# Forgetting attention: decays of past keys taken relative to a block's first query, biases made a block ahead, gate passes spread over tiles

**Profiler page.** One profiled execution on the slowest core, in us unless ns is written; L12 is line 12 of the kernel. 1 busy time (PEld: TensorE's weight loads), 2 busy tenths in 40 slices (PEclk: granted clock), 3 DMA queues, 4 the chain that ended last, 5 costly groups with the idle time before them and its releaser, 6 DMA issues.

```text
span 3458.3 us, 54793 instructions; the slowest of 8 cores (3434.4 to 3458.3 us)
## 1 busy us (share of the span) xinstructions
PE 3329.8 (96%) x18998; PEld 1643.9 (48%) x18998; DVE 1198.0 (35%) x1989; ACT 915.5 (26%) x1571; POOL 860.8 (25%) x1045
## 2 busy tenths in 40 slices
PE   7899999999998999999999999999999999999997
PEld 4555555555544444444444444455544444444443
DVE  0476666667676222222211111111112232111465
ACT  1355555455554111111111111111113331111111
POOL 2233333333334222222200000222221113322233
PEclk9999999999999999999999999999999999999999
DMA  9634333433331313131224443866662115665643
GB/s 166 122 74 81 73 81 70 81 70 71 73 66 33 49 25 49 25 49 25 46 58 104 109 92 81 167 152 141 154 144 48 25 25 126 137 144 140 206 151 118
DMA packets 151702, 315.80 MB, mean 91 GB/s; under 512 B 32112, under 2 KB 57328, under 8 KB 146940
## 3 DMA queue, kind: packets, MB, share of 16 engines
q0 software_dynamic: 39232, 134.54, 24.5%
q1 hardware_dynamic: 112200, 177.76, 17.0%
HBM read 351.46 MB, written 95.32 MB: 129 GB/s over the span
## 4 chain that ended last, share of the span: by engine, by line
PE 88%; DMA 4%; issue 2%; DVE 2%; ACT 2%; POOL 1%; POOLq 0%; ACTq 0%; DVEq 0%; SPq 0%
PE bank L146 88%; DMA m_scr<-mt 1%; DMA xT<-xTp 1%; DMA fv_p<-v 1%; ACT ge L163 1%; DVE st L181 1%; DVE acc L173 1%; POOL aC L173 0%; ACT pt L163 0%; POOL pt L169 0%; DMA wcb<-wcM 0%; ACT k L168 0%; ACT rl L163 0%; POOL mt L173 0%; POOL pt L705 0%
## 5 line engine op out<-in xcount | busy, mean ns | idle before, releaser
L146 PE MATMUL bank<-xT,wcb 128*128 128x512 bf16 (+1 forms) x3840 | 728.2, 343 | 7.1 <-DMA wcb<-wcM 6.5
L146 PE MATMUL bank<-xT,cwb 128*128 128x512 bf16 (+1 forms) x3840 | 702.5, 343 | 8.9 <-DVE us L173 8.1
L146 PE MATMUL bank<-xT,wkqg 128*128 128x512 bf16 (+1 forms) x2880 | 608.3, 348 | 8.7 <-DMA wkqg<-wkqg 5.0
L146 PEld LDWEIGHTS bank<-xT,wcb 128*128 128x128 bf16 x3840 | 327.1, 98 | 370.3 <-issue 13.5
L146 PEld LDWEIGHTS bank<-xT,cwb 128*128 128x128 bf16 x3840 | 325.1, 98 | 373.4 <-issue 16.4
L173 DVE TENSOR_TENSOR mt<-bank,gt 128x512 f32<-128x512 f32 (+1 forms) x240 | 143.5, 598 | 1032.5 <-PE bank L146 883.5
L163 ACT ACTIVATE pt<-st,ncc 128x512 bf16<-128x512 f32 (+4 forms) x492 | 314.8, 647 | 427.0 <-DVE st L181 352.0
L163 ACT ACTIVATE gt<-bank,bm 128x512 f32<-128x512 f32 (+1 forms) x240 | 147.0, 612 | 969.0 <-PE bank L146 965.0
L146 PEld LDWEIGHTS bank<-xT,wkqg 128*128 128x128 bf16 x2880 | 245.4, 99 | 274.1 <-issue 35.2
L181 DVE SCALAR_TENSOR_TENSOR st<-bank,cq 128x512 f32<-128x512 f32 x480 | 291.3, 608 | 201.0 <-PE bank L146 172.9
L173 DVE TENSOR_TENSOR acc<-acc,pt 128x512 f32<-128x512 f32 (+3 forms) x396 | 260.7, 658 | 0.9 <-POOL pt L705 0.4
(11 more groups left out here) (137 smaller groups left out, 2543.8 us busy)
## 6 DMA issues: line engine op xcount, KB each, us to landing
m_scr<-mt SPq DMA_DIRECT2D x128, 256.0 KB, 2.2
pv<-m_scr SPq DMA_DIRECT2D x128, 256.0 KB, 5.5
cwb<-wc POOLq DMA_DIRECT2D x12, 2048.0 KB, 16.8
wkqg<-wkqg POOLq DMA_DIRECT2D x11, 1536.0 KB, 15.1
mw<-wm POOLq DMA_DIRECT2D x16, 1024.0 KB, 13.9
x<-xp SPq DMA_DIRECT2D x16, 1024.0 KB, 7.2
y_p<-rr SPq DMA_DIRECT2D x16, 1024.0 KB, 4.8
wcb<-wcC POOLq DMA_DIRECT2D x16, 896.0 KB, 10.8
```

Of the source, the lines that this page charges most:

```text
L146: return lambda e: e.matmul(out, lhsT=lhsT, rhs=rhs, start=start, stop=stop)
```

**Timings so far.**

| | us |
|---|---|
| median of three executions (3447.4 to 3559.09) | 3447.69 |
| the profiled execution | 3459.89 |
| its span on the slowest core (core 4) | 3458.3 |
| TensorE busy in the span | 3329.8 (96%) |
| VectorE / ScalarE / GpSimd busy | 1198.0 / 915.5 / 860.8 |
| VectorE `st` from scores and `cq`, 480 tiles | 291.3 |
| VectorE sums into `acc`, 396 | 260.7 |
| ScalarE `pt` from `st`, 492 | 314.8 |

**Computes.**

```python
# D_MODEL 2048, SEQ 2048, 12 heads x 128, 64 sample queries on 1024 cached keys
z = einsum('btd,dn->btn', x, w_in)               # q, k, v, f, gates, conv inputs
logf = log_sigmoid(f + fox_bf)
cum = cumsum(logf)                                # per head, over time
s = einsum('bqhd,bkhd->bhqk', q, k) * Dh**-0.5
s = s + cum[q] - cum[k]                           # forgetting decay, causal mask
p = softmax(where(k_pos <= q_pos, s, -1e30))
o_fox = einsum('bhqk,bkhd->bqhd', p, v)
y_fox = (o_fox * silu(g_fox)) @ w_fox_out
# conv branch: b_gate * conv3(c_gate * h_in); memory branch: 4 heads x 256 on 256 tokens
m = g1 * y_fox + g2 * y_conv + g3 * y_mem         # g = sigmoid(x @ w_merge + b)
y = layernorm(DN_ALPHA * x + m @ w_o) * ln_g + ln_b
```

**Modification.** For a tile whose keys lie wholly before the query block, ScalarE reads the scores from PSUM and takes the exponential with the decay from the key to the block's first query as bias. Each block accumulates these tiles and its four diagonal tiles in two banks; a factor `fq`, the decay from the first query to each query, multiplies the sum and the output of the former before the latter are added. VectorE's pass stays on the diagonal tiles. The biases are made after the same block of the head before. The sample block goes the same way, with eight small exponentials. The ScalarE passes of the SiLU gate and of the reciprocal are put into different tiles; the high part of `acc` is cast on VectorE and not on GpSimd. Blocks 3 and 2 change places, scores run four tiles ahead, and `pt` has nine buffers for seven. The convolution's 64-column groups are put between those of 512 columns. The last LayerNorm chunk is worked and stored in four quarters, and the first value weights have a row pitch of 288 elements for 268.

```diff
+    held = set()
     def nextbank():
-        b = (0, 1, 7)[pj[0] % 3]
-        pj[0] += 1
-        return b
+        while True:
+            b = (0, 1, 7)[pj[0] % 3]
+            pj[0] += 1
+            if b not in held:
+                return b
...
         S.add(ACT, COPY(gr[s][:, 0:tn], banks[bk][:, 0:tn]), reads=[bankr[bk]], writes=[r_gr[s]])
-        S.add(ACT, ACTF(ge[s][:, 0:tn], ge[s][:, 0:tn], AF.Ln, bias=1.0), reads=[r_ge[s]], writes=[r_ge[s]])
-        S.add(ACT, ACTF(ge[s][:, 0:tn], ge[s][:, 0:tn], AF.Exp, scale=-1.0), reads=[r_ge[s]], writes=[r_ge[s]])
-        S.add(POOL, TT(dst, gr[s][:, 0:tn], ge[s][:, 0:tn], ALU.mult), reads=[r_ge[s], r_gr[s]], writes=[rdst])
+
+        def log1p():
+            S.add(ACT, ACTF(ge[s][:, 0:tn], ge[s][:, 0:tn], AF.Ln, bias=1.0), reads=[r_ge[s]], writes=[r_ge[s]])
+
+        def gate():
+            S.add(ACT, ACTF(ge[s][:, 0:tn], ge[s][:, 0:tn], AF.Exp, scale=-1.0), reads=[r_ge[s]], writes=[r_ge[s]])
+            S.add(POOL, TT(dst, gr[s][:, 0:tn], ge[s][:, 0:tn], ALU.mult), reads=[r_ge[s], r_gr[s]], writes=[rdst])
+        if now[0] is None:
+            log1p()
+            gate()
+        else:
+            later.append((now[0] + 1, log1p))
+            later.append((now[0] + 2, gate))
...
-    NST, NPT = 3, 7
+    NST, NPT = 2, 9
...
-        for tb in range(4):
-            n = 4 * tb + 4
-            for kc in range(n):
-                if tb == 2 and kc == 5:
-                    tiles.append((h, 4, 0, False, False))
-                    tiles.append((h, 4, 1, False, True))
-                tiles.append((h, tb, kc, kc == 0, kc == n - 1))
+        dg = lambda tb: [(h, tb, kc) for kc in range(4 * tb, 4 * tb + 4)]
+        of = lambda tb: [(h, tb, kc) for kc in range(4 * tb)]
+        one, late = of(1) + dg(1), [(h, 4, 0), (h, 4, 1)]
+        tiles += dg(0) + (one + late if h == 0 else late + one) + of(3) + dg(3) + of(2) + dg(2)
...
+    def make_bias(h, tb):
+        p = h % 2
+        if tb == 0:
+            return
+        c0, n, k0 = NB0[tb], (4 * tb if tb < 4 else 8), (0 if tb < 4 else 16)
+        ref, rr = (cq[:, tb * 512:tb * 512 + 1], r_cq[tb]) if tb < 4 else (cqs[p][:, 0:1], r_cqs[p])
+        S.add(POOL, TS(nb[p][:, c0:c0 + n], ncc[:, k0:k0 + n, h:h + 1].rearrange("p a b -> p (a b)"), ref, ALU.add),
+              reads=[rr, r_ncc], writes=[r_nb[p][tb]])
+        c = 4 * p + tb - 1
+        S.add(POOL, TS(nr[:, c:c + 1], ref, -1.0, ALU.mult), reads=[rr], writes=[r_nr[p][tb]])
+
     def issue_S(i):
-        h, tb, kc, first, last = tiles[i]
+        h, tb, kc = tiles[i]
         sb_ = 2 + take("s", 2)
-        st = take("st", NST)
         p = take_pt(i)
         slots[i] = p
         k = kT[h % 2]
         if tb < 4:
-            z = (4 * h + tb) % 5
+            z = (4 * h + POS[tb]) % 5
             assert qown[z] == (h, tb)
             t0 = tb * 512
             diag = kc >= 4 * tb
             n0 = (kc - 4 * tb) * 128 if diag else 0
             S.add(PE, MM(banks[sb_][:, n0:512], k[:, kc * 128:(kc + 1) * 128], qT[z][:, n0:512], True, True),
                   reads=[r_kT[h % 2][kc // 4], r_qT[z]], writes=[bankr[sb_]])
-            S.add(DVE, STT(stmp[st][:, n0:512], banks[sb_][:, n0:512], SCALE, cq[:, t0 + n0:t0 + 512], ALU.mult, ALU.add),
-                  reads=[bankr[sb_], r_cq[tb]], writes=[r_st[st]])
-            S.add(ACT, ACTF(pt[p][:, n0:512], stmp[st][:, n0:512], AF.Exp, bias=ncc[:, kc, h:h + 1]),
-                  reads=[r_st[st], r_ncc], writes=[r_pt[p]])
             if diag:
+                st = take("st", NST)
+                S.add(DVE, STT(stmp[st][:, n0:512], banks[sb_][:, n0:512], SCALE, cq[:, t0 + n0:t0 + 512], ALU.mult, ALU.add),
+                      reads=[bankr[sb_], r_cq[tb]], writes=[r_st[st]])
+                S.add(ACT, ACTF(pt[p][:, n0:512], stmp[st][:, n0:512], AF.Exp, bias=ncc[:, kc, h:h + 1]),
+                      reads=[r_st[st], r_ncc], writes=[r_pt[p]])
...
+            else:
+                c = NB0[tb] + kc
+                S.add(ACT, ACTF(pt[p][:], banks[sb_][:], AF.Exp, bias=nb[h % 2][:, c:c + 1], scale=SCALE),
+                      reads=[bankr[sb_], r_nb[h % 2][tb]], writes=[r_pt[p]])
         elif kc == 0:
             for c in range(8):
                 S.add(PE, MM(banks[sb_][:, c * NS:(c + 1) * NS], kcT[:, c * 128:(c + 1) * 128], qs[h % 2][:], True, True),
                       reads=[r_kc, r_qs[h % 2]], writes=[bankr[sb_]])
-            S.add(DVE, STT(stmp[st][:], banks[sb_][:], SCALE, csd[:].rearrange("p a b -> p (a b)"), ALU.mult, ALU.add),
-                  reads=[bankr[sb_], r_csd], writes=[r_st[st]])
-            S.add(ACT, ACTF(pt[p][:], stmp[st][:], AF.Exp), reads=[r_st[st]], writes=[r_pt[p]])
+            for c in range(8):
+                S.add(ACT, ACTF(pt[p][:, c * NS:(c + 1) * NS], banks[sb_][:, c * NS:(c + 1) * NS], AF.Exp,
+                                bias=nb[h % 2][:, 24 + c:25 + c], scale=SCALE),
+                      reads=[bankr[sb_], r_nb[h % 2][4]], writes=[r_pt[p]])
...
+    def make_decay(h, tb):
+        src, rs, out, ro = (cq[:, tb * 512:(tb + 1) * 512], r_cq[tb], fq, r_fq) if tb < 4 else (cqs[h % 2][:], r_cqs[h % 2], fs, r_fs)
+        c = 4 * (h % 2) + tb - 1
+        S.add(ACT, ACTF(out[:], src, AF.Exp, bias=nr[:, c:c + 1]), reads=[rs, r_nr[h % 2][tb]], writes=[ro])
...
+    def next_decays(i, h, tb):
+        if h + 1 < H:
+            load_cq(h + 1, tb)
+            later.append((i + 8, lambda: make_bias(h + 1, tb)))
...
+            part = 0 if kc < 4 * tb else 1
+            if kc == 0 or kc == 4 * tb:
+                obank[(h, tb, part)] = 4 + take("o", 3)
+            Ob = obank[(h, tb, part)]
...
+            if kc == 4 * tb - 2:
+                assert fown[0] is None
+                fown[0] = (h, tb)
+                make_decay(h, tb)
+            if kc == 4 * tb - 1:
+                S.add(DVE, TT(A[:], A[:], fq[:], ALU.mult), reads=[rA, r_fq], writes=[rA])
             if last:
                 hi, lo = take_pt((i, 0)), take_pt((i, 1))
-                S.add(POOL, COPY(pt[hi][:], A[:]), reads=[rA], writes=[r_pt[hi]])
+                S.add(DVE, COPY(pt[hi][:], A[:]), reads=[rA], writes=[r_pt[hi]])
 
                 def s1():
                     S.add(DVE, TT(pt[lo][:], A[:], pt[hi][:], ALU.subtract), reads=[rA, r_pt[hi]], writes=[r_pt[lo]])
 
                 def s2():
                     assert pown[hi] == (i, 0) and pown[lo] == (i, 1)
+                    assert rown[0] is None
+                    rown[0] = (h, tb)
                     lb = 2 + take("s", 2)
                     S.add(PE, MM(banks[lb][:], onesb[:, :], pt[hi][:], True, False), reads=[r_pt[hi], r_const], writes=[bankr[lb]])
                     S.add(PE, MM(banks[lb][:], onesb[:, :], pt[lo][:], False, True), reads=[r_pt[lo], r_const], writes=[bankr[lb]])
-                    row_recip(rl[:], banks[lb][:], lb)
-                later.append((i + 2, s1))
+                    S.add(ACT, ACTF(rl[:], banks[lb][:], AF.Ln), reads=[bankr[lb]], writes=[r_rl])
+
+                def s2b():
+                    S.add(ACT, ACTF(rl[:], rl[:], AF.Exp, scale=-1.0), reads=[r_rl], writes=[r_rl])
+
+                def s3():
+                    assert rown[0] == (h, tb)
+                    rown[0] = None
+                    if tb == 0:
+                        finish_block(h, tb, rl[:], r_rl, banks[Ob][:], [bankr[Ob]], 512)
+                        return
+                    Of = obank[(h, tb, 0)]
+                    assert fown[0] == (h, tb)
+                    fown[0] = None
+                    S.add(DVE, TT(fq[:], banks[Of][:], fq[:], ALU.mult), reads=[bankr[Of], r_fq], writes=[r_fq])
+                    S.add(DVE, TT(fq[:], banks[Ob][:], fq[:], ALU.add), reads=[bankr[Ob], r_fq], writes=[r_fq])
+                    finish_block(h, tb, rl[:], r_rl, fq[:], [r_fq], 512)
+                later.append((i + 1, s1))
                 later.append((i + 3, s2))
-                later.append((i + 6, lambda: finish_block(h, tb, rl[:], banks[Ob][:], Ob, 512)))
-                if h + 1 < H:
-                    load_cq(h + 1, tb)
+                later.append((i + 4, s2b))
+                later.append((i + 6, s3))
+                next_decays(i, h, tb)
...
+            Ob = nextbank()
+            held.add(Ob)
+            obank[(h, 4)] = Ob
             for c in range(8):
-                S.add(PE, MM(banks[Ob][:, 0:NS], vc[:, c, :], pt[p][:, c * NS:(c + 1) * NS], c == 0, False),
+                S.add(PE, MM(banks[Ob][:, 0:NS], vc[:, c, :], pt[p][:, c * NS:(c + 1) * NS], c == 0, c == 7),
                       reads=[r_pt[p], r_vc], writes=[bankr[Ob]])
-        else:
-            vv, rv = vslice(h, 16, NS)
-            S.add(PE, MM(banks[Ob][:, 0:NS], vv, pt[p][0:NS, 0:NS], False, True), reads=[r_pt[p], rv], writes=[bankr[Ob]])
-            p0 = slots[i - 1]
-            assert pown[p0] == i - 1
             for c in range(8):
```

(188 more changed lines are left out.)

77 lines of the change are left out of this document (30 added, 47 removed).

**Outcome.** About level: a run takes 0.33% more time than it did.

| | before | after |
|---|---|---|
| median, us (13 executions of each) | 3452.84 | 3468.68 |
| median without the disturbed executions (11 and 9), us | 3451.25 | 3463.51 |
| lowest, us | 3447.4 | 3454.71 |
| ratio of after to before | | 1.0033, 95% interval 1.0018 to 1.0048 |
| the profiled execution, us | 3459.89 | 3456.13 |

The change made the kernel slower by a third of a per cent, where 2% faster was forecast. Some executions of either kernel, and of those in the experiments, were disturbed by a lower clock on the cores of a die; the medians contain them where nothing else is said, the ratios do not. The profiled execution of after lies near the lowest of its thirteen, so its trace is read for where the time went, and the ratio for how much.

The account below looks back on a forecast made before the run. TensorE was taken to bound the kernel, busy for 3329.8 of 3458.3 us; gains of 40 + 17 + 7 + 5, near 69 us, gave about 3379 us. The prediction was 3380 us, range 3340 to 3420.

Parts of the forecast that it names:

- the sum: Whole kernel: gains of 40 + 17 + 7 + 5 us, near 69 us, giving about 3379 us.
- The prediction's warning: Attention score banks, freed in order by ScalarE: 288 tiles each held 0.2 us longer cost 58 us; time near 3450 us.
- the forecast's direction: Whole kernel: faster; chances 0.46 for faster by over 2%, 0.50 for within 2%, 0.04 for slower by over 2%.
- The chain of the softmax: Attention stage: of 55 us of TensorE waits for the softmax chain, 40 us go; some stay at the block ends.
- the 17.0 us of waits for VectorE's pass on the scores: Attention stage: part of the 55 us; 24 of 40 prompt tiles a head lose the pass, some 175 us of VectorE.
- The clock: Attention stage: granted clock typically 0.97 costs some 35 us over 1000 us; with fewer waits perhaps half returns, 17 us.
- Convolution and end: Convolution: 64-column groups between large ones save 7 of 8.1 us; last stretch: last chunk's passes in quarters save about 5 us.

**Why the prediction was wrong.**

The prediction was 3380 us, 2% faster: of the 55 us that TensorE waited for the softmax chain in the attention stage 40 gone, 17 us of clock back, 7 us in the convolution and 5 us at the end. Measured was a ratio of 1.0033, 1.0018 to 1.0048.

- **The step that failed, and the main cause: the sum put at nothing the loads that moved with the code.** The sample tiles went to the start of each head, and the load of the next head's cached keys and values with them, directly behind the weight loads and in front of the stores of `v`. On the slowest core these stores took 5.8 us to land (median; 3.1 before) and up to 15.8; `v` has two buffers, so VectorE stood for 50.2 us a core for them (10.1 before), and TensorE waited 15.5 to 35.0 us for VectorE's copy of `v` (at most 1.5 before). With only the cache load put 13 tiles later, the kernel took 3432.96 us, ratio 0.9948: this alone is worth 0.85% and turns the sign. The reverse agrees: the kernel before, with only its sample block and the cache load in it moved to the head's start, stood 33.4 us a core for these stores and took 3474.25 us in one execution. The weight loads are part of the collision: with them moved to two thirds of the head and the cache load left, `v`'s stores landed in 2.4 us. The Trainium skill, "DMA: Bandwidth & Descriptors", section "Issuing engines are not separate DMA queues", says that transfers issued from different engines run on the same 16 DMA engines. The trace agrees: loads issued by GpSimd delay stores issued by SyncE.
- **The second cause: the sample tile's eight exponentials.** The prediction counted them as nothing too. They took 3.17 us a head and held a score bank, where TensorE then waited 1.89 us; with one VectorE pass and one exponential of 0.62 us in their place the wait fell from 21 to 3.4 us and the kernel to 3436.9 us, ratio 0.9966. The prediction's warning had the right engine and bank, but the wrong tiles: it feared 0.2 us on each of the 288 tiles before the diagonal, and all of ScalarE's exponentials together are waited for 3.4 us once the eight are gone. On the slowest core a pass over 64 columns took 316 ns in the mean, one over 512 columns 689 ns, so most of a small pass is a fixed cost. The Trainium skill, "ScalarE: Activation LUTs", section "What ACT_TABLE_LOAD costs", gives an activation with a bias per partition a fixed part of about 280 ns and 0.833 ns a column. By it 64 columns would take about 333 ns, an estimate; the trace agrees with its 316 ns.
- **With both undone the forecast's direction holds:** 3414.79 us, ratio 0.9897. That is about half of the forecast gain.
- **The chain of the softmax:** 40 us were taken as gone of 55.3, and 35.0 went on the slowest core. The term that was wrong in it is the 17.0 us of waits for VectorE's pass on the scores. The pass was taken off 24 of 40 tiles a head, and the wait is 15.2 us still; as means of the eight cores it rose, 12.6 to 15.1. It can only come from the tiles that keep the pass, the diagonal ones and the sample's second. This shows in the kernel with both causes undone: all of TensorE's waits in the stage are 44.0 us a core there for 58.3 before, 14.3 us less and not 40; 15.4 of the 44.0 are for that pass and 13.7 still for `v`.
- **The clock:** 17 us were to come back. The mean granted clock of the ten stretches from 150 to 1150 us, slowest core, rose from 0.967 to 0.973 only. With both causes undone it is 0.985, about 18 us of 1000 by the same reckoning as the forecast's (13 us by the means of the eight cores, 0.974 and 0.987). So this term came in once the new waits were gone.
- **Convolution and end came near:** TensorE idles 9.9 us less from 1150 to 3000 us (7 forecast); from the last chunk's statistics to the end of the span it is 12.5 us for 15.6, 3.1 us less (5 forecast).

What stays open: why, with the cache load back, VectorE still stands 28.7 us a core for stores of `v` and not 10.1. The traces show a candidate that no run tests: where a head loads value weights, the first store of `v` is issued 13.0 to 14.7 us after that load in the kernel before and 9.8 to 11.5 us after it in the changed one, with the cache load moved or not (two cores, three heads each), while the load takes 19 to 27 us to land. How much of the rest of the gap between 3414.79 and 3380 us these waits explain is open too. The runs that moved the weight loads only carried the collision to the stores of `k` (3473.57 us, waits of 32.3 to 49.0 us a core for its copy).

**What to carry to other kernels.**

When a piece of work is moved in the program, list the transfers that are issued from inside it, and look at what is in flight at the new place: a load that nobody waits for soon can still delay a store whose buffer is wanted in a few microseconds. A wait named for an evacuation copy, which empties a PSUM bank (here `v` and `k`), may be a store that has not landed; follow it one step further back. Splitting one pass over a tile into eight costs its fixed part eight times, and on a bank that has only one twin it is TensorE that pays.

**What was not expected of the hardware.**

In the case shown, a wait of TensorE was followed by slower work: after a stretch of 5.1 us with 0.39 us of matmuls the next 5.6 us ran at a granted clock of 0.58, near the lower of the two levels, 1.2 of 2.4 GHz. So this one wait of 4.75 us cost about 2.4 us more (5.6 x 0.42, an estimate from these rows). Whether a few long waits cost more in this way than many short ones is not shown: the changed kernel had the longer waits, and its mean clock in the stage was no lower (0.978 for 0.974, means of the eight cores).
